# The low part of four x blocks computed on GpSimd instead of VectorE

## The diff under test

VectorE still writes the high part of every slot block. From block 5 on (the fourth slot block) it returns there, and GpSimd subtracts: in its loop, after the modulation of block q + 3 and before its low part of an output weight, it waits for the high part of block q + 2 and writes the low part.

```diff
+        FIRST_POOL_LOW = SLOT0 + 3
...
                 v.tensor_copy(x_split[q][:, 0], x_raw[q]).then_inc(h_hi, 1)
+                if q >= FIRST_POOL_LOW:
+                    return
                 v.wait_ge(h_hi, q)
                 v.tensor_tensor(x_split[q][:, 1], x_raw[q], x_split[q][:, 0].bitcast(F32), ALU.subtract)\
                  .then_inc(h_lo, 1)
...
+            def x_low(q):
+
+                g.wait_ge(h_hi, q)
+                g.tensor_tensor(x_split[q][:, 1], x_raw[q], x_split[q][:, 0].bitcast(F32), ALU.subtract)\
+                 .then_inc(h_lo, 1)
...
             for q in range(SLOT0 + 1, NB):
                 if q + 3 < NB:
                     modulate(q + 3)
+                if FIRST_POOL_LOW <= q + 2 < NB:
+                    x_low(q + 2)
                 if q - OUT_AT in range(GT):
```

## The computation

```python
h = x * (1 + scale1) + shift1                      # and the same for the context
cv, cg, rx, rg = split(h @ w_in)                   # 512 columns each
y_cv = silu(layer_norm(dwconv31(cv * sigmoid(cg))))
xr = dwconv4(rx)                                   # latent and context
for d in (forward, backward):                      # RG-LRU: gates are block-diagonal products of xr
    a = exp(-8 * sigmoid(xr @ wa) * softplus(-lam))
    u = sqrt(1 - a * a) * sigmoid(xr @ wx) * xr
    h_d = linear_scan(a, u, start=last context state)
y_rg = (h_f + h_b) * gelu(rg)
x = layer_norm(alpha * x + g1 * (concat(y_cv, y_rg) @ w_out))
x = layer_norm(alpha * x + g2 * conv_ffn(x * (1 + scale2) + shift2))
```

## Baseline

| what | value |
|---|---|
| time, median of 2 runs | 619.51 us (618.95 to 620.08) |
| the profiled execution: time, span of its slowest core | 619.18 us, 617.3 us |
| TensorE, VectorE, ScalarE, GpSimd busy | 557.3, 477.6, 320.4, 311.1 us |
| of 240 to 260 us: TensorE, VectorE, ScalarE, GpSimd busy | 16.82, 19.72, 14.75, 9.04 us |
| of 280 to 300 us: the same | 12.42, 19.67, 17.34, 5.32 us |
| VectorE's high part of a block, 2,080 columns per partition | 1.30 us, mean of 8 |
| VectorE's low part of a block | 2.38 us, mean of 8 |

### Profiler output for the unedited kernel

One profiled execution on the slowest core, in us unless ns is written; L12 is line 12 of the kernel. 1 busy time (PEld: TensorE's weight loads), 2 busy tenths in 40 slices (PEclk: granted clock), 3 DMA queues, 4 the chain that ended last, 5 costly groups with the idle time before them and its releaser, 6 DMA issues.

```text
span 617.3 us, 8533 instructions; the slowest of 8 cores (611.0 to 617.3 us)
## 1 busy us (share of the span) xinstructions
PE 557.3 (90%) x3118; PEld 494.6 (80%) x3118; DVE 477.6 (77%) x908; ACT 320.4 (52%) x522; POOL 311.1 (50%) x202
## 2 busy tenths in 40 slices
PE   5679999999997998888697689999999999999992
PEld 2259789978997897786476289999999999999981
DVE  0642699999878899999892748878768677686876
ACT  1132566249787987697820734444444444444441
POOL 0023789914374235114014177676665766657465
PEclk7568999979998999899799779999999999999997
DMA  8979996212230344341928016444344344543321
GB/s 235 332 247 302 297 282 200 104 58 82 104 137 36 105 143 165 105 170 69 317 91 287 0 44 215 151 139 141 132 171 136 137 138 136 162 145 129 112 102 69
DMA packets 23482, 94.53 MB, mean 153 GB/s; under 512 B 2704, under 2 KB 2832, under 8 KB 21136
## 3 DMA queue, kind: packets, MB, share of 16 engines
q1 hardware_dynamic: 22432, 90.31, 44.0%
q10 hardware_dynamic: 1008, 3.67, 1.9%
HBM read 92.92 MB, written 1.05 MB: 152 GB/s over the span
## 4 chain that ended last, share of the span: by engine, by line
PE 61%; DVE 22%; DMA 6%; ACT 5%; issue 2%; POOL 2%; SPq 1%; POOLq 0%; DVEq 0%; ACTq 0%
PE ps L559 41%; PE ps L783 8%; PE ps L734 5%; DMA work<-w_ada 4%; DVE work L1572 4%; DVE work L1236 4%; PE ps L684 3%; DVE work L1279 3%; DVE work L1269 2%; DMA work<-w_mix 2%; DVE work L1265 2%; DVE work L1258 1%; ACT work L902 1%; ACT work L909 1%; PE ps L613 1%
## 5 line engine op out<-in xcount | busy, mean ns | idle before, releaser
L1647 POOL TENSOR_TENSOR ring<-work,ring 128x1024 fp32r<-128x1024 f32 x82 | 196.6, 2410 | 202.9 <-ACT ring L839 138.2
L559 PE MATMUL ps<-x,ring 128*128 128x384 f32 (+1 forms) x1344 | 247.9, 344 | 8.3 <-DVE x L1521 4.3
L559 PEld LDWEIGHTS ps<-x,ring 128*128 128x128 f32 x1344 | 241.8, 192 | 15.9 <-issue 10.4
L1572 DVE SCALAR_TENSOR_TENSOR work<-ps,work 128x252 f32<-128x252 f32 (+1 forms) x352 | 167.1, 480 | 56.9 <-ACT work L1082 46.7
L559 PE MATMUL ps<-x,keep 128*128 128x260 f32 (+2 forms) x864 | 117.2, 297 | 7.4 <-DVE work L1236 6.7
L559 PEld LDWEIGHTS ps<-x,keep 128*128 128x128 f32 x864 | 114.2, 195 | 9.5 <-issue 8.4
L839 ACT ACTIVATE ring<-work 128x1024 fp32r<-128x1024 f32 x82 | 86.1, 1054 | 38.3 <-DMA work<-w_mix 17.0
L1668 POOL TENSOR_SCALAR work<-work,mod 128x260 f32<-128x260 f32 x64 | 51.0, 814 | 62.8 <-DMA work<-x_slot 62.8
L1082 ACT ACTIVATE work<-ps,work 128x256 f32<-128x256 f32 x44 | 24.8, 564 | 71.9 <-PE ps L559 71.7
L1223 DVE SCALAR_TENSOR_TENSOR work<-ps,pars,work 128x384 f32<-128x384 f32 x100 | 55.2, 606 | 0.8
L783 PE MATMUL ps<-ring,x 128*128 128x512 f32 x216 | 52.6, 392 | 0.0
(11 more groups left out here) (173 smaller groups left out, 536.1 us busy)
## 6 DMA issues: line engine op xcount, KB each, us to landing
work<-w_up SPq DMA_DIRECT2D x44, 512.0 KB, 3.4
work<-w_ada SPq DMA_DIRECT2D x32, 512.0 KB, 9.3
work<-w_mix SPq DMA_DIRECT2D x24, 512.0 KB, 8.4
work<-w_down SPq DMA_DIRECT2D x22, 512.0 KB, 3.2
work<-x_slot SPq DMA_DIRECT2D x8, 1040.0 KB, 6.3
work<-w_ada SPq DMA_DIRECT2D x8, 1024.0 KB, 19.4
work<-gate ACTq DMA_DIRECT2D x7, 512.0 KB, 3.6
work<-rows SPq DMA_DIRECT2D x2, 1024.0 KB, 7.6
```

The lines of the kernel that those rows point to most:

```text
L559: mm = pe.matmul(dst, w[:, a, k * P:(k + 1) * P], x[:, b, k, lo:lo + n], start=k == 0 and i == 0, stop=k == KT - 1 and i == 2)
L1572: v.scalar_tensor_tensor(out=part, in0=z_of(p, s)[:, dr:dr + OWN // GRID_W, at:at + w], scalar=tap_w[:, p, s, k:k + 1], in1=part, op0=ALU. ...
L1647: g.tensor_tensor(hi[:, 1], land[LAND_OF[i]], hi[:, 0].bitcast(F32), ALU.subtract)\
```

## A guess before measuring

The prediction took VectorE to bound the kernel from about 212 to 299 us. It summed 7.2 - 1.5 - 1.5, about 4 us of gain, to 619.5 - 4 = 615.5 us, 80% range 612 to 619.5.

## On the chip

Change in run time: +0.64%.

The changed kernel took 623.85 us in the median (11 runs), the kernel before 620.56 us (10 runs). The ratio is 1.0064, 95% interval 1.0047 to 1.0081: about 4 us slower (the two medians stand 3.3 us apart). Two runs of each kernel, at 635 to 674 us, in which a die had a lower clock, are in the medians but not in the ratio. The range of the prediction ended at 619.5 us.

A forecast was written before the change was run, and what follows sets the result against it.

The forecast's parts named there:

- VectorE bounds the stage: From about 212 to 299 us the chain of waits was said to run almost wholly on VectorE.
- the first of the four subtractions: VectorE's subtraction at 204 us: removing it buys nothing, since VectorE idles 2.4 us soon after, waiting for TensorE at 211.75.
- the other three: VectorE's subtractions at 224, 240 and 260 us, said to be on the chain: removing them gains 7.2 us.
- GpSimd needs 4.8 us for a block's low part: GpSimd's subtraction of 2,080 columns should take 4.8 us, as one of 1,024 columns took 2.35 us.
- interference costs VectorE 1.5 us: Three longer GpSimd operations overlapping VectorE's work may together cost VectorE 1.5 us.
- block 7's low part comes late: Low part there at 251 to 252 us against 242.8 before; VectorE's taps begin at 258.5, not 257.0: 1.5 us lost.
- The strongest way to the other side: Block 8's load and modulation stretched, block 7's low part at 260 us, taps 3 us later than before: 622 us.

## Looking back

### Why the prediction was wrong

The main cause: the work did not leave VectorE's time when it left VectorE. While GpSimd executes an instruction that reads SBUF, a VectorE instruction with two SBUF operands stands still until it ends, and most of what VectorE does in this stage has two. That the reads are what matters was shown by experiment; that two operands in SBUF are needed on VectorE's side rests on rows of the timelines. In the slowest core of the changed kernel four VectorE instructions waited 4.8 us (6.49 against 1.65), 3.3 us (3.85 against 0.56), 1.7 us (3.42 against 1.69) and 2.1 us (3.30 against 1.22), 11.9 us together; the three removed subtractions that lay on the path were worth 7.2 us. That is a loss of 4.7 us. The eight cores agree: what such instructions take beyond their shortest time comes to 4.9 to 5.6 us in this stage before, and to 16.6 to 17.9 us after. A wait of 0.7 us for a load, and instructions stretched by 0.2 to 0.3 us, bring it near the 5.8 us by which that core's stage is longer than in the slowest core before (91.3 against 85.5 us). When GpSimd filled the low part instead of subtracting, for the same 4.7 us at the same place, and so read nothing, the kernel took 644.64 us, where on the same chip, another than the first, the changed kernel took 649.44 us and the kernel before 645.1 to 645.7 us; with the weights' low parts of this stage filled as well it took 639.01 us.

By the Trainium skill, page "SBUF — State Buffer", section "Who interferes with whom", VectorE and GpSimd share a pair of ports as an exclusive lock, and a VectorE instruction with two SBUF inputs contends with a GpSimd instruction that reads SBUF, "not with one that only writes it". The traces agree as to who waits: 6.49 us beside the subtraction, 1.21 us beside the fill, and no change for instructions with one input in PSUM (2.44 us for six). The ports themselves no trace shows.

Point by point:

- That VectorE bounds the stage, and that the first of the four subtractions buys nothing while the other three are worth 2.33 + 2.56 + 2.33 = 7.2 us: right as the price of the removed work. The stage that VectorE bounds begins at 209.95 us, where it began at 210.1 us. The gain was there and was overpaid.
- That GpSimd needs 4.8 us for a block's low part: right, 4.67 to 4.72 us when nothing blocks it.
- That interference costs VectorE 1.5 us: this step failed. It had seen the mark of it, one subtraction of 3.29 us where its twins took 1.23, and took it for a slowdown of an overlap of unknown size. It is a wait for the rest of GpSimd's instruction, or of two that adjoin, up to 4.8 us each time, and it measured 11.9 us. The sum would have been 7.2 - 11.9 = -4.7 us. The row allowed a better price. It shows 2.06 us for one overlap, where three longer ones were put at 0.5 us each. And that subtraction, from 280.74 to 284.03 us, ended 1.1 us after this GpSimd instruction of the kernel before, which ended at 282.95 us (start us, us, line, operation, tiles):

```profile
279.58 3.37 POOL L1647 TENSOR_TENSOR x<-work,x 128x1024 fp32r<-128x1024 f32 x1
```

- Not in the prediction at all: the weight's low part moved. It used to start on the first tap of a block, beside six instructions that read PSUM. Queued behind the subtraction of x it meets the multiplies and scans. It has a large share of the loss: with this instruction alone replaced by a fill, the changed kernel took 645.23 in place of 649.44 us.
- That block 7's low part comes late, at 251 to 252 us, and costs 1.5 us: wrong. Block 8's load landed at 236.4 us, block 7's low part was there at 247.3 us, and TensorE, which waited for VectorE's taps, began that block at 251.0 us. The first half of its products took 7.5 us and not 5.75, and still ended at 258.5 us, before VectorE came to its taps at 263.53 us. Lateness cost little, as the waits on VectorE covered it: TensorE waited for GpSimd once, 0.8 us. It showed where those waits were taken away (with fills for both kinds of low part TensorE waited 3.4 us) and where it grew (9.3 us with the subtraction cut into eight). Rows of TensorE after:

```profile
228.16 6.02 PE L560 MATMUL ps<-x,keep 128*128 128x260 f32 x48 [0.83 <-POOL x L1684]
...
251.01 7.46 PE L560 MATMUL ps<-x,keep 128*128 128x260 f32 x48 [2.42 <-DVE work L1239]
```

- The strongest way to the other side named 622 us, by a low part at 260 us. The side came true, by another way: that low part was there at 247.3 us, so the nearness of 622 to the measured 623.85 us is luck.

That the waits shrink if the subtraction is cut was a miss of the explanation above: in eight pieces the kernel took 650.63 us, no better than 649.44 us in one. There VectorE's instructions with two SBUF operands lose mostly 0.3 to 0.45 us each, and four scans lose 3.3 us.

What stays open: with both kinds of reads gone, the kernel was faster than before by 5.2 us by the ratio (0.992; the interval gives 3.6 to 6.8 us), and the stage by 3.35 us. The stage of before is from the first chip, and zeros in the low parts may alter what TensorE's clock is granted; neither was tried apart.

### What to carry to other kernels

Before work goes from VectorE to GpSimd, list what VectorE does meanwhile: beside a GpSimd instruction that reads SBUF, instructions with two SBUF operands had its remaining time added to their own here, those with an operand in PSUM did not, and beside one that only writes neither did. A subtraction that takes 2.4 us on VectorE and 4.7 us on GpSimd is then a loss, unless it fits beside PSUM readers; cutting it into eight did not help here. And look at what stands behind the new instruction in GpSimd's order: a position that kept it out of the way may be held by the semaphore it waits for, and is lost when GpSimd comes to it late.

### What the runs showed that was not expected

A waiting VectorE instruction does not always get its turn between two GpSimd instructions. At 225.05 us it waited through two adjoining ones (4.72 and 2.42 us) and took 6.49 us; at 265.88 us it ran between two (at 268.22 us), and GpSimd's second was stretched to 3.37 us from 2.35. At the first place seven of the eight cores show one VectorE multiply of 6.48 to 7.54 us, and core 6 two waits, 4.65 and 3.32 us. What decides it the runs do not show. Eight modulations, which take 4.34 us at their shortest, took 10.06 us at 213.07 us beside VectorE's multiplies and scans, while those lost at most 0.3 us each: there it was GpSimd that paid. Of the subtraction in eight pieces this does not hold, where both engines lost.
